# A ring of seven gather buffers, and x1 of tiles 2, 4 and 5 kept on chip

## The chip, the cores and the metric

The kernel runs on one core of one Trainium2 chip. The metric is the device time of one execution in microseconds; the kernel before took 3128.4 us (median of three runs, 3127.5 to 3134.21).

## The reference

One layer of a decoder over a prompt of 1024 tokens and eight samples of 8 tokens (64 tokens), model width 1024. Each of two halves ends in a LayerNorm:

```
x1 = LN1(alpha*x  + Mixer(x))     # recurrent, short-convolution and memory-attention heads, one output projection
y  = LN2(alpha*x1 + PEER(x1))     # 8 heads; per token and head the best 16 of 16384 experts

PEER, per token t, head h and chosen expert k:
  act = gelu(dot(x1[t], u_tab[e]));   out[t] += softmax_gate * act * v_tab[e]
```

A chosen expert is one row of u_tab and one of v_tab, 1024 floats each. For 1088 tokens times 8 heads times 16 experts that is about 140,000 pairs of rows, 8 KB each, which are gathered from device memory.

## The kernel before

**Tiles and slots.** The tokens are cut into nine tiles: eight of 128 prompt tokens and one of the 64 sample tokens. PEER runs tile after tile in 1088 numbered slots, 128 for a prompt tile and 64 for the last. One slot takes 128 rows (8 tokens times 16 experts, of one head), each with its u and its v:

- GpSimd issues one indirect DMA (L706) of 128 rows of 8 KB into buffer `n % RING` of a ring. It waits first until the slot `RING` earlier has been combined (`used`).
- TensorE copies eight token rows of x1 over the partitions (`replicate`, L984) and ScalarE takes them out of PSUM (L1204); this is once for a group of slots of the same tokens.
- VectorE takes the dot of the u half with those rows (L1654), once the gather has landed.
- ScalarE makes gelu (L1225), gate (L1229) and a 32-column weight set (L1234) from it.
- TensorE adds the weighted v half into PSUM (`combine`, L1002) and raises `used`, which sets the buffer free.

**Blocks.** The mixer runs over three blocks of tiles: 0 to 2, 3 to 5, 6 to 8. Block 0 runs in a lead before the first slot and into the first slots. The blocks after it are laid between the slots of earlier tiles by a table of steps: `PLAN` gives each engine a list of (step, block, name, argument), and after each slot `mix(n)` issues what is due at step n. Block 1 begins at step 80, block 2 at step 368. In a block, `l2` is the last part of LN1 on VectorE (its rows stand in `z_all`), `dv` on ScalarE the square root that `l2` waits for, `xt` and `xe` transpose x1 for the query projection, `wq`, `wa` and `we` make the queries, and `z` and `oq` the output projection.

**Where x1 waits for its tile.** x1 is needed in slot order, up to some 340 slots after LN1 made it. `x1_half(t, half)` names its place. It has its own layout: the right half of the columns stands with the two halves of the partitions exchanged. Tiles 6 to 8 stay in the places where LN1 wrote them. Tiles 0 to 5 use two buffers `x1b`, by `t % 2`. Of these, tiles 1 and 3 are copied there on ScalarE (`ro`, L1177 to L1179, three copies for a tile). Tiles 0, 2, 4 and 5, for which `stored(t)` is true, are stored to device memory by SyncE (`s1`, L637) and loaded again in three pieces (`load_x1`, L596 to L598), when the buffer's last tile has left as y. The tile's y is written in place over x1, and SyncE stores it (L604 to L606) in slot 28 of the next tile.

**The arena.** All large buffers are cut from one arena of 50552 columns: the ring (2048 columns a buffer), the block's zones, three windows for streamed weights, queries, keys, and `x1b` (1024 columns a buffer). In the lead, the first ring buffers hold the memory tokens' inputs, and the last two hold half of the first block's output weights `w_out`; so GpSimd waits at slot `RING - 2` for the first half of that projection (`op`, TensorE L863). Streamed weights of 512 KB come over SyncE (L571).

The order on SyncE is its program order. `past_block` on ScalarE and `xT` on SyncE wait for the x1 stores before the zones that hold x1 are written again.

Of the kernel before, what the change touches and what calls it, by code (L numbers as in the profile page):

```python
# [11 lines left out]
D = 1024  # L12
# [9 lines left out]
PH, DK, NK, TOPK = 8, 128, 128, 16  # L22
SIDES = 2 * PH
TILES = SEQ // P
RING = 8
SETS = 4
COLS = 8
HALF = D // 2
# [77 lines left out]

def stored(t):

    return t in (0, 2, 4, 5)


def stores(i, t):
# [5 lines left out]
def put(eng, step, b, name, arg=0):  # L118
    PLAN[eng].append((step, b, name, arg))
# [12 lines left out]
def plan_later_block(b):  # L132

    o = BASE[b]
    put("sp", o - 6, b, "xT")
    put("sp", o + 150, b, "ln")
    for i, (name, c) in enumerate(PROJ[b]):
        put("pe", o + 8 * i, b, "half", (name, c))
        put("pe", o + 8 * i + 4, b, name, c)
        put("act", o + 8 * i + (6 if i < 14 else 7), b, name, c)  # L140
    for c in range(CL):
        x = o + 16 + 24 * c
        put("dve", x + 9, b, "cv", c)
        put("pe", x + 15, b, "gr", c)
        put("act", x + 15, b, "sr", c)
        put("pe", x + 15, b, "gi", c)
        put("act", x + 15, b, "si", c)
        put("act", x + 16, b, "ta", c)
        put("dve", x + 18, b, "ra", c)
        put("dve", x + 20, b, "rc", c)  # L150
        put("act", x + 23, b, "sd", c)
        put("dve", x + 25, b, "re", c)
    put("dve", o + 89, b, "sh", 0)
    put("dve", o + 128, b, "sh", 1)

    def attend(r, x):
        put("dve", x + 1, b, "mx", r)
        put("act", x + 2, b, "ex", r)
        put("dve", x + 3, b, "nz", r)
        put("pe", x + 5, b, "at", r)  # L160
        put("act", x + 6, b, "tc", r)

    for r in range(ROUNDS[b]):
        x = o + 18 + 16 * r
        put("pe", x, b, "as", r)
        attend(r, x)
        put("pe", x + 8, b, "av", r)
        put("dve", x + 9, b, "ty", r)
    x = o + 140
    if b == 2:  # L170
        put("dve", o + 15, b, "q2")
        for i in range(4):
            put("pe", o + 78 + 8 * i, b, "ss", i)
            put("pe", o + 114 + 8 * i, b, "sv", i)
        put("act", o + 104, b, "cs")
        put("pe", o + 106, b, "sr4")
        attend(ROUNDS[b], o + 106)
        put("dve", o + 139, b, "ty", ROUNDS[b])
        x = o + 150
    for g, at, no in ((G_LRU, 116.5, 120), (G_MEM, 118 if b == 1 else 142, 124 if b == 1 else 145), (G_SC, 133, 136)):  # L180
        for k in GROUPS[g][1]:
            put("act", o + int(at) - 1, b, "sq", (k, 1))
        put("pe", o + at, b, "nm", (g, 1))
        put("act", o + int(at) + (3 if g == G_LRU else 2), b, "rm", (g, 1))
        put("dve", o + no, b, "no", (g, 1))
    for half in range(2):
        for kp in range(4):
            put("pe", x + 28 * half + 6 * kp, b, "oq", (half, kp))
        for ti in range(3):
            put("act", x + 28 * half + 24, b, "z", (ti, half))  # L190
    x += 56
    for ti in range(3):
        plan_norm(b, ti, x + 6 * ti)
        if stored(3 * b + ti):
            put("sp", x + 6 * ti + 6, b, "s1", ti)
        else:
            put("act", x + 14 if b == 1 else x + 6 * ti + 9, b, "ro", ti)
        for hh in range(2):
            put("pe", x + 6 * ti + 6 + hh, b, "xt", (ti, hh))
            put("act", x + 6 * ti + 7 + hh, b, "xe", (ti, hh))  # L200
    plan_queries(b, x + 21, 4)
# [160 lines left out]
def build(nc, A, O):  # L362
# [41 lines left out]
    keysT = a.take(SIDES * NK)  # L404
    onehot = a.take(4 * TOPK * TOPK)
    cand, scr = onehot[:, 0:512], onehot[:, 512:768]
    x1b = [a.take(D) for _ in range(2)]
    w_out = [ring[RING - 2][:, 0:D], ring[RING - 2][:, D:], ring[RING - 1][:, 0:D], ring[RING - 1][:, D:],
             queries[:, 8 * 4 * P:10 * 4 * P], queries[:, 10 * 4 * P:], ln2[:, 0, :], ln2[:, 1, :]]
    xrep = [a.take(D) for _ in range(2)]  # L410
# [68 lines left out]
    def x1_half(t, hf):  # L479

        if t < 6:
            return x1b[t % 2][:, hf * HALF:(hf + 1) * HALF]
        if t == TILES or hf == 0:
            return z_all[2][t - 6][:, 0:HALF]
        return turned[t - 6]
# [81 lines left out]
    def _(sp):  # L567
# [44 lines left out]
        def run(b, name, arg):  # L612
            if name == "xT":
                if b:
                    after(sp, "pe", b - 1, *(("xt", (2, 1)) if b == 1 else ("oq", (1, 3))))
                    if b == 1:
                        for i in (0, 2):
                            sp.wait_ge(st_x1[i], stores(i, 2))
                        after(sp, "act", 0, "ro", 1)
                t0, _, n_, _ = BLOCKS[b]  # L620
                for i in range(2):
                    ks = slice(i * KD // 2, (i + 1) * KD // 2)
                    load(f"xT{i}", x8(zone1, b)[:, ks, :], A["xT"][:, ks, t0:t0 + n_])
            elif name == "win":
                if arg >= WIN:
                    weight(arg)
            elif name == "kvo":
                after(sp, "dve", 0, "kc", MC - 1)
                for c_ in range(MC):
                    sp.dma_start(O["kv"][c_ * P:(c_ + 1) * P, :], kvst[:, c_, :]).then_inc(st_kv, 16)  # L630
            elif name == "zx":
                after(sp, "pe", b, "sC", CS - 1)
                load(ld_zx[arg], z_all[b][arg], A["x_tok"][3 * b + arg])
            elif name == "s1":
                t = 3 * b + arg
                after(sp, "dve", b, "l2", (arg, 1))
                sp.dma_start(O["x1"][t * P:(t + 1) * P, :], z_all[b][arg]).then_inc(st_x1[arg], 16)  # L637
            elif name == "b0":
                load_x1(0)
            elif name == "ln":  # L640
                sp.wait_ge(k_mm, scored(3 * b - 2, 3))
                load("ln", ln1, A["ln"][0:2].partition_broadcast(P))
            yield
# [25 lines left out]
        for n in range(NSLOT):  # L669
# [4 lines left out]
            t = SLOT[n][0]  # L674
# [354 lines left out]
    def _(act):  # L1029
# [5 lines left out]
        def past_block(b):  # L1035

            after(act, "dve", b - 1, "sh", CS - 1)
            for g in range(3):
                after(act, "pe", b - 1, "nm", (g, 1))
                after(act, "dve", b - 1, "no", (g, 1))  # L1040
            if b == 1:
                act.wait_ge(k_mm, scored(0, 1))
            else:
                after(act, "pe", b - 1, "xt", (2, 1))
                for i in range(3):
                    act.wait_ge(st_x1[i], stores(i, 5))

        def run(b, name, arg):
            n_, n0 = cols(b), BLOCKS[b][1]
# [100 lines left out]
            elif name == "w0":  # L1150
                k, si = arg // 4, arg % 4
                if arg == 0:
                    after(act, "dve", b, "sh", CS - 1)
                after(act, "pe", b, "w0", arg)
                ins = A_(q_of(0, k)[:, si * P:(si + 1) * P], bank[MB[arg % 3]][:, 0:P], ACT.Copy)  # L1155
            elif name in ("wa", "we"):
                k, si = arg // 4, arg % 4
                after(act, "pe", b, "wq" if name == "we" else name, arg)
                if b and si == 0:
                    act.wait_ge(k_mm, scored(3 * b - 1, k))  # L1160
                t0, t1 = (1 if (b, name) == (0, "we") else 0), (2 if b == 2 else 3)
                bk = bank[MB[arg % 3]]
                if b == 2:
                    A_(q_of(TILES, k)[:, si * NS:(si + 1) * NS], bk[:, 2 * P:2 * P + NS], ACT.Copy)
                ins = A_(q_all[:, t0:t1, k, si * P:(si + 1) * P],  # L1165
                         bk[:, 0:(t1 - t0) * P].rearrange("p (t n) -> p t n", t=t1 - t0), ACT.Copy)
            elif name == "ro":
                t, z_ = 3 * b + arg, z_all[b][arg]
                after(act, "dve", b, "l2", (arg, 1))
                if t == TILES:  # L1170
                    after(act, "pe", b, "xt", (arg, 1))
                    ins = A_(z_[HP:P, 0:HALF], z_[HP:P, HALF:], ACT.Copy)
                else:
                    if b == 1:
                        act.wait_ge(st_y, 48 * (t - 1))
                    if b < 2:
                        A_(x1_half(t, 0), z_[:, 0:HALF], ACT.Copy)  # L1177
                    A_(x1_half(t, 1)[0:HP, :], z_[HP:P, HALF:], ACT.Copy)
                    ins = A_(x1_half(t, 1)[HP:P, :], z_[0:HP, HALF:], ACT.Copy)  # L1179
            elif name == "E0":  # L1180
                softmax_exp(arg)
            elif name == "G0":
                copy_gates(arg)
            elif name == "C0":
                copy_rep(0)
# [577 lines left out]
```

## Time and profile before

| | |
|---|---|
| median of three runs | 3128.4 us (3127.5 to 3134.21) |
| the profiled execution's own time | 3130.84 us |
| its span, first to last instruction | 3129.0 us |
| busy: TensorE, VectorE, ScalarE, GpSimd | 2483.7, 2150.1, 1400.3, 1231.7 us |
| bytes moved by DMA | 1239.60 MB, of which gathers 1140.92 MB |
| mean DMA rate over the span | 396 GB/s |

The profile is one execution. Engines are PE (TensorE), PEld (its weight loads), DVE (VectorE), ACT (ScalarE), POOL (GpSimd) and SP (SyncE). A group of instructions is given by its line, its busy time, the idle time of the engine just before it, and what ended most of that. "DMA share" is the busy share of the sixteen DMA engines, taken together; it may come out a little over 1. A dot whose idle time ended by the gather's DMA began when the gather had landed, so the distance of such dots is the distance of landings.

### The profile page before, as it was taken

Reading aid. Unit: us, or ns where it says so; the run is one execution under the profiler, and the core shown is the slowest. Engines: PE = TensorE matmul, PEld = TensorE weight load, DVE = VectorE, ACT = ScalarE, POOL = GpSimd, SP = SyncE. Lnnn points to the kernel's source line nnn. Section 1 sums busy time; section 2 is a strip of 40 time slices with the busy share of each in tenths; the row PEclk is TensorE's granted clock in tenths of the full one; section 3 lists DMA queues with packets and bytes.
Section 4 is the critical chain, followed back from the end, with each engine's and each line's share of the span. In section 5 each row is a group of like instructions: output and inputs, shape, how many; then the busy total and the mean of one; then the engine's idle time right before and its main releaser. Section 6 shows DMA issues by size and latency. Waiting matters only on the chain.

```text
span 3129.0 us, 36184 instructions
## 1 busy us (share of the span) xinstructions
PE 2483.7 (79%) x10228; PEld 733.3 (23%) x10228; DVE 2150.1 (69%) x4941; ACT 1400.3 (45%) x4040; POOL 1231.7 (39%) x1092
## 2 busy tenths in 40 slices
PE   9989988889886998888878879866666766666676
PEld 5633322222221332223322213311111111100010
DVE  3675778888756577887776686676667666764554
ACT  2335455555445343554544353443334444433343
POOL 0034544454444444444334334343444343443342
PEclk9999999999897998989989979967777677776777
DMA  5369999999999999999999999999999999999997
GB/s 217 133 258 416 405 417 416 390 409 420 420 421 415 418 420 418 413 402 401 420 420 415 420 374 420 420 422 421 421 421 416 421 410 421 409 422 421 421 405 319
DMA packets 186889, 1239.60 MB, mean 396 GB/s; under 512 B 21056, under 2 KB 24384, under 8 KB 46528
## 3 DMA queue, kind: packets, MB, share of 16 engines
q0 software_dynamic: 156672, 1140.92, 88.5%
q1 hardware_dynamic: 29872, 95.84, 8.0%
q8 instruction: 82, 1.34, 0.2%
q14 instruction: 119, 0.97, 0.1%
q10 hardware_dynamic: 144, 0.52, 0.1%
HBM read 1230.03 MB, written 7.17 MB: 395 GB/s over the span
## 4 chain that ended last, share of the span: by engine, by line
issue 49%; POOL 33%; PE 8%; DMA 7%; DVE 1%; ACT 1%; POOLq 0%; SPq 0%; DVEq 0%; ACTq 0%
POOL arena L706 33%; DMA arena<-in_uv,idxT 7%; PE ps L733 2%; PE ps L1002 1%; PE ps L863 1%; PE ps L984 1%; DVE arena L1654 1%; PE ps L913 0%; POOLq L698 0%; PE ps L943 0%; PE ps L753 0%; DMA consts<-in_consts 0%; PE ps L769 0%; PE ps L797 0%; ACT wset L1234 0%
## 5 line engine op out<-in xcount | busy, mean ns | idle before, releaser
L706 POOL DMA_INDIRECT arena<-in_uv,idxT x1088 | 1231.5, 1132 | 1869.0 <-PE ps L1002 1618.7
L1654 DVE CUSTOM_DVE_ANT_0 arena<-arena 128x1024 f32<-128x1024 f32 x1088 | 1326.5, 1223 | 788.8 <-DMA arena<-in_uv,idxT 716.5
L1002 PE MATMUL ps<-arena,wset 128*32 128x512 f32 x4352 | 1370.7, 735 | 616.5 <-ACT wset L1234 614.2
L1225 ACT ACTIVATE gel<-acts 128x1 f32<-128x1 f32 x1088 | 219.1, 201 | 1292.3 <-DVE acts L1654 1290.3
L1002 PEld LDWEIGHTS ps<-arena,wset 128*32 128x32 f32 x4352 | 174.1, 118 | 1516.6 <-ACT wset L1234 1340.4
L1229 ACT ACTIVATE wt<-gel,gT 128x1 f32<-128x1 f32 x1088 | 320.5, 295 | 103.4 <-ACT gel L1225 3.7
L1234 ACT ACTIVATE wset<-arena,wt 128x32 f32<-128x32 f32 x1088 | 349.5, 321 | 36.1
L733 PE MATMUL ps<-arena 128*128 128x384 f32 (+1 forms) x768 | 308.0, 522 | 6.5 <-DMA arena<-in_xT 6.5
L913 PE MATMUL ps<-arena 128*128 128x384 f32 (+3 forms) x896 | 289.6, 452 | 0.7 <-DVE small L1430 0.7
L984 PE MATMUL ps<-arena 32*128 32x512 f32 x704 | 236.1, 752 | 3.2 <-ACT arena L1204 3.0
L913 PEld LDWEIGHTS ps<-arena 128*128 128x128 f32 x896 | 148.2, 193 | 199.7 <-issue 155.8
L1204 ACT ACTIVATE arena<-ps 128x1024 f32<-128x1024 f32 x176 | 177.3, 1007 | 31.6 <-PE ps L984 31.5
L733 PEld LDWEIGHTS ps<-arena 128*128 128x128 f32 x768 | 136.1, 199 | 230.9 <-issue 182.0
L1225 ACT ACT_TABLE_LOAD x75 | 96.2, 1283 | 11.4 <-DVE acts L1654 10.1
L984 PEld LDWEIGHTS ps<-arena 32*128 32x128 f32 x704 | 60.4, 209 | 151.7 <-issue 137.9
L884 PE MATMUL ps<-arena 128*128 128x512 f32 x160 | 92.9, 663 | 0.0
L1654 DVE DVE_READ_ACCUMULATOR2_ANT acts<- 128x1 f32 x1088 | 89.1, 82 | 0.0
L1165 ACT ACTIVATE arena<-ps 128x384 f32<-128x384 f32 (+1 forms) x48 | 20.7, 430 | 58.6 <-PE ps L913 58.6
L863 PE MATMUL ps<-arena 128*128 128x512 f32 x96 | 44.0, 615 | 1.9 <-issue 1.9
L1524 DVE MAX8 val<-ps 128x8 f32<-128x128 f32 x136 | 40.0, 294 | 7.3 <-PE ps L943 6.0
L943 PE MATMUL ps<-arena 128*128 128x128 f32 x256 | 43.4, 321 | 1.0 <-ACT arena L1155 1.0
L943 PEld LDWEIGHTS ps<-arena 128*128 128x128 f32 x256 | 36.7, 221 | 28.5 <-issue 22.7
(180 smaller groups left out, 1547.1 us busy)
## 6 DMA issues: line engine op xcount, KB each, us to landing
arena<-in_wq SPq DMA_DIRECT2D x56, 512.0 KB, 8.0
arena<-in_w_in SPq DMA_DIRECT2D x47, 512.0 KB, 7.9
arena<-in_uv,idxT POOLq DMA_INDIRECT x1088, 15.7
arena<-in_w_outs SPq DMA_DIRECT2D x24, 512.0 KB, 8.0
arena<-in_ln SPq DMA_DIRECT2D x4, 1024.0 KB, 13.5
arena<-in_xT SPq DMA_DIRECT2D x4, 768.0 KB, 19.2
out_y<-arena SPq DMA_DIRECT2D x18, 128.0 KB, 9.6
arena<-in_wkv SPq DMA_DIRECT2D x1, 2048.0 KB, 15.6
```

What stands on the lines that cost most here:

```text
L706: pool.indirect_dma_start(out=ring[n % RING], out_offset=None, in_=A["uv"], in_offset=bass.IndirectOffsetOnAxis(ap=idxT[t % 2][:, col:col ...
L733: last = mm(out_, w_[:, kk, :], x_[:, kk, :], start=kk == 0, stop=kk == KD - 1)
L884: last = mm(bank[MB[ti]], y_, w_[:, k2, :], start=k == 0, stop=k == KD - 1)
L913: last = mm(o_[:, 0:hi - lo], w_[:, k, :], x8(zone2, b)[:, k, lo:hi], start=k == 0, stop=k == KD - 1)
L943: last = mm(scores[u][:, si * NK:(si + 1) * NK], q_of(t, k)[:, si * P:(si + 1) * P], keysT[:, a_:a_ + NK], start=True, stop=True)
L984: last = mm(xr[:, hf * HALF:(hf + 1) * HALF], sel_s[lo:lo + 32, m_, :], x1_half(t, hf)[lo:lo + 32, :], start=True, stop=True)
L1002: last = mm(ps[r0:r0 + 32, hf * HALF:(hf + 1) * HALF], wset[n % SETS][:, :], v[:, hf * HALF:(hf + 1) * HALF], start=first, stop=final)
L1204: A_(xrep[g % 2], xr, ACT.Copy).then_inc(xr_cp, 1)
L1225: A_(gel[:, n % COLS:n % COLS + 1], acts[:, n % COLS:n % COLS + 1], ACT.Gelu).then_inc(gelus, 1)
L1229: A_(wt[:, n % COLS:n % COLS + 1], gel[:, n % COLS:n % COLS + 1], ACT.Copy, scale=gT[t % 2][:, col:col + 1]).then_inc(weights, 1)
L1234: A_(wset[n % SETS][:, :], masks[:, m_, :], ACT.Copy, scale=wt[:, n % COLS:n % COLS + 1]).then_inc(sets, 1)
L1654: V.tensor_tensor_reduce(out=ring[n % RING][:, 0:D], in0=ring[n % RING][:, 0:D], in1=xrep[g % 2], scale=1.0, scalar=0.0, op0=ALU.mult, op1 ...
```

## The change

The ring has seven buffers. The 2048 columns that this frees go to two more buffers for x1, so that tiles 0 to 5 use four, by `t % 4`. `stored(t)` is true for tile 0 alone: tiles 2, 4 and 5 are copied on ScalarE (`ro`) as tiles 1 and 3 were. In block 1 the copies stand at step `x + 6 * ti + 9` for each tile (285, 291 and 297; tile 3's stood at 290). Waits for stores that are gone go too. A copy of tile 4 or 5 waits until y of the tile four earlier has been stored.

```diff
-RING = 8
+RING = 7
 def stored(t):
-    return t in (0, 2, 4, 5)
+    return t == 0
 ...
         if stored(3 * b + ti):
             put("sp", x + 6 * ti + 6, b, "s1", ti)
         else:
-            put("act", x + 14 if b == 1 else x + 6 * ti + 9, b, "ro", ti)
+            put("act", x + 6 * ti + 9, b, "ro", ti)
 ...
-    x1b = [a.take(D) for _ in range(2)]
+    x1b = [a.take(D) for _ in range(4)]
 ...
         if t < 6:
-            return x1b[t % 2][:, hf * HALF:(hf + 1) * HALF]
+            return x1b[t % 4][:, hf * HALF:(hf + 1) * HALF]
 ...
                     if b == 1:
-                        for i in (0, 2):
-                            sp.wait_ge(st_x1[i], stores(i, 2))
-                        after(sp, "act", 0, "ro", 1)
+                        sp.wait_ge(st_x1[0], stores(0, 2))
+                        after(sp, "act", 0, "ro", 2)
 ...
                 after(act, "pe", b - 1, "xt", (2, 1))
-                for i in range(3):
-                    act.wait_ge(st_x1[i], stores(i, 5))
+                act.wait_ge(st_x1[0], stores(0, 5))
 ...
-                    if b == 1:
-                        act.wait_ge(st_y, 48 * (t - 1))
+                    if b == 1 and t >= 4:
+                        act.wait_ge(st_y, 48 * (t - 3))
                     if b < 2:
                         A_(x1_half(t, 0), z_[:, 0:HALF], ACT.Copy)
```

## Rows read from the trace of the kernel before

**Rows 1.** The page's slices: 40 equal parts of the span, 78.2 us each.

```profile
DMA  5369999999999999999999999999999999999997
GB/s 217 133 258 416 405 417 416 390 409 420 420 421 415 418 420 418 413 402 401 420 420 415 420 374 420 420 422 421 421 421 416 421 410 421 409 422 421 421 405 319
```

**Rows 2.** The page's costliest groups: busy, mean ns | idle before, what ended it.

```profile
L706 POOL DMA_INDIRECT arena<-in_uv,idxT x1088 | 1231.5, 1132 | 1869.0 <-PE ps L1002 1618.7
L1654 DVE CUSTOM_DVE_ANT_0 arena<-arena 128x1024 f32<-128x1024 f32 x1088 | 1326.5, 1223 | 788.8 <-DMA arena<-in_uv,idxT 716.5
...
L984 PE MATMUL ps<-arena 32*128 32x512 f32 x704 | 236.1, 752 | 3.2 <-ACT arena L1204 3.0
```

**Rows 3.** The gathers' line alone: duration in ns, first and last start, landing.

```profile
L706 POOL DMA_INDIRECT arena<-in_uv,idxT x1088: 932/937/5517, 176.2 to 3100.1; - x182
...
DMA to landing us min/median/max: 6.2/15.7/21.6
```

**Rows 4.** Stretches: length, busy time of each engine, TensorE's clock, DMA share, GB/s.

```profile
195.00:215.00 20.00, 17.32 (x123) 5.96 (x122) 12.89 (x23) 11.56 (x27) 8.20 (x7) 1.00 0.73 274
545.00:570.00 25.00, 21.73 (x144) 7.57 (x144) 24.21 (x52) 15.09 (x43) 10.33 (x9) 1.00 0.98 377
612.00:632.00 20.00, 17.20 (x109) 5.13 (x106) 14.63 (x36) 13.99 (x32) 6.34 (x6) 0.77 0.91 347
985.00:1025.00 40.00, 29.45 (x91) 6.91 (x91) 29.08 (x51) 23.39 (x61) 17.19 (x14) 0.71 1.01 409
1412.00:1426.00 14.00, 13.09 (x100) 4.57 (x98) 8.22 (x20) 7.56 (x22) 6.07 (x5) 0.78 0.82 314
1845.00:1865.00 20.00, 14.86 (x42) 3.62 (x42) 17.08 (x32) 13.78 (x36) 8.71 (x7) 0.74 0.81 299
...
666.50:984.60 318.10, 262.67 (x1011) 71.33 (x1011) 227.56 (x482) 152.41 (x429) 139.84 (x117) 0.90 1.01 420
```

**Rows 5.** Transfers of x1 (KB each, us to landing), and SyncE's longest wait in total.

```profile
scratch_x<-arena SPq DMA_DIRECT2D x4, 512.0 KB, 8.0
...
arena<-scratch_x SPq DMA_DIRECT2D x4, 256.0 KB, 10.9
arena<-scratch_x SPq DMA_DIRECT2D x8, 128.0 KB, 13.3
...
SPq L604 <- DVEq L1640: 1079.6, 8, 323.0
```

**Rows 6.** Dots in order of time, 1080 to 1089 us: start, duration, idle before.

```profile
1080.25 1.23 DVE L1654 CUSTOM_DVE_ANT_0 arena<-arena 128x1024 f32<-128x1024 f32 x1 [1.25 <-DMA arena<-in_uv,idxT]
...
1088.97 1.23 DVE L1654 CUSTOM_DVE_ANT_0 arena<-arena 128x1024 f32<-128x1024 f32 x1 [1.23 <-DMA arena<-in_uv,idxT]
```

**Rows 7.** SyncE in order of time, 1353 to 1354 us.

```profile
1353.23 0.33 SPq L571 DMA_DIRECT2D arena<-in_w_in  x1
1353.67 0.68 SPq L596 DMA_DIRECT2D arena<-scratch_x  x1
```

**Rows 8.** Dots in order of time, 1355 to 1371 us.

```profile
1355.63 1.22 DVE L1654 CUSTOM_DVE_ANT_0 arena<-arena 128x1024 f32<-128x1024 f32 x1 [1.33 <-DMA arena<-in_uv,idxT]
...
1370.12 1.22 DVE L1654 CUSTOM_DVE_ANT_0 arena<-arena 128x1024 f32<-128x1024 f32 x1 [1.17 <-DMA arena<-in_uv,idxT]
```

**Rows 9.** Dots in order of time, 1709 to 1726 us.

```profile
1709.90 1.23 DVE L1654 CUSTOM_DVE_ANT_0 arena<-arena 128x1024 f32<-128x1024 f32 x1 [1.26 <-DMA arena<-in_uv,idxT]
...
1723.36 1.23 DVE L1654 CUSTOM_DVE_ANT_0 arena<-arena 128x1024 f32<-128x1024 f32 x1 [0.61 <-DMA arena<-in_uv,idxT]
1725.85 1.23 DVE L1654 CUSTOM_DVE_ANT_0 arena<-arena 128x1024 f32<-128x1024 f32 x1 [0.65 <-DMA arena<-in_uv,idxT]
```

**Rows 10.** GpSimd in order of time, 195 to 197 us.

```profile
195.12 0.94 POOL L706 DMA_INDIRECT arena<-in_uv,idxT  x1 [11.61 <-PE ps L863]
196.36 0.94 POOL L706 DMA_INDIRECT arena<-in_uv,idxT  x1 [0.30 <-issue]
```

**Rows 11.** GpSimd and a dot in order of time, 1856 to 1870 us.

```profile
1856.00 1.84 POOL L706 DMA_INDIRECT arena<-in_uv,idxT  x1 [0.44 <-PE ps L1002]
1860.24 1.81 POOL L706 DMA_INDIRECT arena<-in_uv,idxT  x1 [2.40 <-PE ps L1002]
...
1869.78 1.23 DVE L1654 CUSTOM_DVE_ANT_0 arena<-arena 128x1024 f32<-128x1024 f32 x1
```

**Rows 12.** ScalarE's copies of tile 3, and VectorE's wait before tile 4's `l2`.

```profile
1006.30 0.61 ACT L1177 ACTIVATE arena<-arena 128x512 f32<-128x512 f32 x1
1006.92 0.63 ACT L1178 ACTIVATE arena<-arena 64x512 f32<-64x512 f32 x1
...
994.88 0.16 DVE L1506 RECIPROCAL mv<-mv 128x1 f32<-128x1 f32 x1 [3.37 <-ACT mv L1142]
```

## The prediction

> **What bounds the kernel now.** I read the page's slices first, then the costliest groups, then stretches of the span one by one. From the fourth slice (235 us) on, the sixteen DMA engines are busy nine tenths or more of nearly every slice and move 390 to 422 GB/s [rows 1]; before that runs the lead of the first block, and the first gather goes out at 176.2 us [rows 3]. The costliest groups say the same from the other side [rows 2]: GpSimd, which issues one gather for each of 1088 slots, sits idle 1869.0 us, mostly until a combine on TensorE (L1002) sets a ring buffer free, and VectorE's dot (L1654) waits 716.5 us for a gather that has not landed. Between those two waits lies the transfer itself: a gather takes 15.7 us from issue to landing in the median and 6.2 us at the least [rows 3]. In a quiet stretch dots that wait for the DMA follow each other at 1725.85 - 1723.36 = 2.49 us [rows 9]. So 15.7 / 2.49 = 6.3 of the eight buffers are in transfer or queued for it, and the other 1.7 are being used. In such a stretch no compute edit moves the time; bytes do.
>
> The stretches then show where this does not hold [rows 4]. From 666.5 to 984.6 the DMA share is 1.01. It falls to 0.73 at 195 to 215, 0.98 and 0.91 at 545 to 570 and 612 to 632, 0.82 at 1412 to 1426 and 0.81 at 1845 to 1865. There the mixer work of a block, put between the slots on VectorE, ScalarE and TensorE, holds the dots up, all eight buffers fill, and GpSimd has nothing to issue into. DMA time lost in such a dip is not made up, for the DMA has no slack after it. So the change is a trade: less to move against a shallower ring that runs dry sooner.
>
> **What goes.** Before, x1 of tiles 0, 2, 4 and 5 is stored (4 transfers of 512 KB) and loaded again (256 KB and twice 128 KB each) [rows 5]; of these only tile 0's stay, and they lie before the first gather. Three stores and three loads go, 3.1 MB. Their price I take from the spacing of the dots that wait for the DMA:
> - A 512 KB weight load alone: the dots from 1080.25 to 1088.97 are three gathers apart, 8.72 - 3 x 2.49 = 1.25 us over [rows 6].
> - Tile 4's load goes out at 1353.67, beside one weight load [rows 7]. From 1355.63 to 1370.12 are four gathers: 14.49 - 4 x 2.49 = 4.53 us over, less 1.25 for the weight, so 3.3 us for the load [rows 8].
> - Tile 5's load, again beside one weight: 1709.90 to 1723.36 is four gathers, 13.46 - 9.96 = 3.5, less 1.25, so 2.25 us [rows 9].
> - Tile 2's load (649 us, also beside one weight) I take at tile 4's price, 3.3 us. The stores move 512 KB as a weight load does: 3 x 1.25 = 3.75 us.
>
> Sum: 3.3 + 3.3 + 2.25 + 3.75 = 12.6 us. The other end is by bytes: 3.1 MB at the 420 GB/s of a full stretch [rows 4] is 7.5 us. I take 12.6: a dot waits for its whole gather, so the spacing shows what the last of the sixteen engines took, while bytes give their mean; and these spacings stand beside the very transfers that go.
>
> The Trainium skill (DMA: Bandwidth & Descriptors, Anatomy of one DMA) prices a transfer at 2.0 us fixed plus its bytes at 436 GB/s. An estimate by that page would make the removed 3.1 MB worth 7.2 us, since the fixed part overlaps here, and the sum below would come out 5.4 us higher, at about 3132. The dots' spacing of 3.3 us for 512 KB speaks against it.
>
> Nothing waits for these transfers before, so only their DMA time counts: TensorE's replicate (L984), which waits for the load, has 3.2 us of idle time in all, 3.0 of it behind ScalarE [rows 2]. SyncE loses twelve issues; its queue is in order, but it spends 1079.6 us in one wait for VectorE alone [rows 5], and the weight loads behind the dropped instructions wait for TensorE anyway. I put that at nothing.
>
> **What comes: a ring of seven.** In a full stretch one buffer less takes the queue from 6.3 gathers to 5.3, still above the 6.2 / 2.49 = 2.5 that one gather's own latency asks for, so it costs nothing there. In a dip gather n is issued when gather n+1 was. If the queue had run empty, one gather's DMA time (2.49 us) is lost; if it would have kept two or more, none. Dip by dip:
> - Head. Before, six gathers go out at once and the seventh waits for the output projection until 195.12, the eighth follows at 196.36 [rows 10]. With seven buffers w_out lies one buffer earlier, so the sixth already waits for 195.12, and the chain is one gather behind from there, with a DMA share of 0.73 to show that the queue is empty: 2.5 us.
> - 545 to 632: share 0.98, then 0.91; the use of the buffers runs late throughout, so both are one dip: 2.5 us.
> - 1845 to 1865: counted from the first, the issue at 1856.00 is gather 600 and that at 1860.24 gather 601 [rows 11]. With seven, gather 600 goes out at 1860.24 and lands at 1866.4 at the earliest. Before, gather 602's dot began at 1869.78, so gather 600 had landed two spacings earlier, by 1864.7. That is late by 1.7 us at least, and 2.5 if the engine was dry: 2.5.
> - 985 to 1025 (share 1.01, but bursty) and 1412 to 1426 (0.82): the nearest of the others; I take half a gather each, 2.5 together, with 0 and 5 as ends.
>
> Sum 10.0 us; the ends are 0 (seven always suffice) and 15 (every dip of the list whole, the double one counted twice).
>
> **ScalarE's copies.** Keeping x1 costs three copies a tile (L1177 to L1179), 0.61 + 2 x 0.63 = 1.9 us [rows 12]. Tiles 2, 4 and 5 add them (5.6 us in all), and tile 3's move five steps forward, to step 285, ahead of the square root of tile 4's LayerNorm. VectorE already waits 3.37 us for that root at 994.88 [rows 12], with dots queued behind it, so 1.9 us go on that chain. Dots there run behind landed gathers, so it costs only what makes the ring dry; half, 0.9 us. Tile 4's copies land where tile 3's stood; tile 5's and tile 2's fall on ScalarE where TensorE is the later one. Ends: 0 and 5.6. The new wait for y of tile t-4 (step 291 and 297) is long met: y of tile 0 leaves in slot 156, of tile 1 in slot 284.
>
> **Sum.** -12.6 + 10.0 + 0.9 = -1.7 us. The profiled execution took 3130.84 (span 3129.0 and 1.84 around it), 2.4 above the median of 3128.4; against the median I forecast 3126.7, say 3127. About 0.2% (6.3 us) is what a measurement of this kernel tells from no change, so this is no change.
>
> **Rivals.**
> 1. Seven are as good as eight. For it: 1.01 over long stretches and a queue of 5.3 [rows 3, 4]. Against it: the dips, where the queue is visibly short. Then -12.6, or -7.5 by bytes: 3116 to 3121. Chance 0.22.
> 2. Seven run dry in more places, slower. The mechanism is the burst itself: under traffic a gather needs more than its least 6.2 us, so a dip that eight buffers bridge with one gather left is dry with seven. Places: the stretch of tile 3 to 5's LayerNorm (985 to 1025, twice, with the copies), 1412 to 1426, the second half of 545 to 632 and the end of the head. That is five gathers, 12.5 us in place of the 2.5 taken: +10 on -1.7, 3137. It decides from some three gathers beyond my list (8 us). For it: 0.82 and 0.91 [rows 4] already with eight; against it: 0.98 and 1.01 in two of the places. Chance 0.22.
> 3. The change does less than it says: the removed transfers cost bytes only (-7.5) and the rest holds, +3.4, 3132. It stays within 0.2%. Chance 0.1.
>
> **How the numbers follow.** The forecast has 0.46. The ends -12.6 + 0 and -7.5 + 15 + 5.6 are wide; 3117 to 3137 leaves the outer parts of rivals 1 and 2, about 2 in 10. Faster by over 0.2% is rival 1, 0.22; slower is rival 2, 0.22; within is forecast and rival 3, 0.56.
>
> **What would show it.** In the changed profile: tile 0's scratch transfers alone; the weight's 1.25 us left where tile 4's and 5's loads stood; median time to landing near 15.7 - 2.5 = 13.2 us; the sixth gather at about 195 us; DMA shares below 0.73, 0.91 and 0.81 in the same dips, and 1.01 elsewhere. It is wrong if a full stretch falls below 1.01, if new dips appear, or if the dips keep their depth.

## The result and the profile after

The changed kernel takes 3138.36 us (median of 20 runs, 3133.51 to 3144.76), the kernel before 3132.61 us (20 runs). The ratio is 1.0021, with a 95% interval of 1.0014 to 1.0027: 6.6 us slower (4.4 to 8.5). The forecast was 1.7 us faster, and the time lies just outside the range of 3117 to 3137. Of the 11.4 us between the forecast's 3127 and 3138.36, 4.2 are not the change's: the kernel before took 3132.61 in these runs, where the forecast started from 3128.4. Against the kernel before, the forecast is off by 8.3 us. In the text below, microseconds of a comparison are the ratio's distance from 1 times the time of before, with the interval in brackets.

The profiled execution of the changed kernel took 3141.32 us, some 3 us more than its median; a single trace places a loss, but its size is taken from the runs. The page's slices, as [rows 1], and its two groups, as [rows 2]:

```profile
DMA  5369999999999999999999999999999999999997
GB/s 217 133 261 387 407 417 398 391 396 410 419 421 408 403 419 417 419 416 403 419 419 420 415 372 419 420 421 418 421 418 404 421 409 421 406 421 421 421 400 325
...
L705 POOL DMA_INDIRECT arena<-in_uv,idxT x1088 | 1219.4, 1121 | 1895.5 <-PE ps L1001 1643.2
L1652 DVE CUSTOM_DVE_ANT_0 arena<-arena 128x1024 f32<-128x1024 f32 x1088 | 1327.1, 1223 | 809.4 <-DMA arena<-in_uv,idxT 740.7
```

The DMA still bounds the whole. But the fourth slice fell from 416 to 387 GB/s and the seventh from 416 to 398, and the dots wait 740.7 us for gathers instead of 716.5. The gathers' line alone, as [rows 3], and the transfers of x1 that are left, as [rows 5]:

```profile
L705 POOL DMA_INDIRECT arena<-in_uv,idxT x1088: 932/939/5454, 175.4 to 3113.5; - x182
...
DMA to landing us min/median/max: 5.3/13.0/17.9
```

```profile
scratch_x<-arena SPq DMA_DIRECT2D x1, 512.0 KB, 3.2
arena<-scratch_x SPq DMA_DIRECT2D x1, 256.0 KB, 3.9
arena<-scratch_x SPq DMA_DIRECT2D x2, 128.0 KB, 4.2
```

The change does what it says: tile 0's transfers alone are left, and the time to landing fell by 2.7 us, about the 2.49 us of one gather: the queue is one gather shorter. The stretches of [rows 4] in the changed kernel, at the times where the same slots now stand (length, busy time of each engine, TensorE's clock, DMA share, GB/s):

```profile
195.00:215.00 20.00, 17.47 (x114) 6.06 (x112) 11.67 (x22) 9.41 (x22) 6.29 (x5) 0.83 0.68 261
300.00:345.00 45.00, 45.00 (x219) 17.68 (x218) 31.43 (x85) 19.18 (x56) 18.25 (x15) 1.00 0.96 375
515.00:535.00 20.00, 19.77 (x72) 6.46 (x68) 13.44 (x31) 9.03 (x28) 13.00 (x9) 1.00 0.85 345
553.00:578.00 25.00, 22.27 (x148) 7.71 (x148) 24.17 (x51) 15.15 (x43) 10.86 (x9) 1.00 0.93 353
620.00:640.00 20.00, 17.30 (x112) 5.93 (x114) 14.37 (x36) 13.54 (x32) 7.56 (x7) 0.83 0.80 307
722.00:737.00 15.00, 12.95 (x48) 4.22 (x47) 11.98 (x20) 10.67 (x32) 7.83 (x6) 1.00 0.99 384
995.00:1035.00 40.00, 28.20 (x82) 6.69 (x84) 28.06 (x48) 24.40 (x61) 15.35 (x13) 0.70 0.97 383
1418.00:1432.00 14.00, 11.69 (x102) 3.87 (x102) 9.98 (x23) 8.52 (x26) 6.36 (x5) 0.92 0.91 332
1850.00:1870.00 20.00, 15.65 (x112) 4.37 (x110) 17.60 (x36) 14.45 (x37) 8.10 (x8) 0.74 0.89 324
676.00:994.00 318.00, 256.85 (x1014) 69.62 (x1012) 229.40 (x488) 154.53 (x433) 141.26 (x118) 0.93 1.01 417
1900.00:2470.00 570.00, 419.01 (x1688) 96.56 (x1686) 389.61 (x900) 234.19 (x744) 234.85 (x220) 0.78 1.01 418
```

And the stretches of before that [rows 4] does not have, for the new dips:

```profile
300.00:340.00 40.00, 40.00 (x197) 14.78 (x197) 29.98 (x82) 16.33 (x47) 18.37 (x13) 1.00 0.98 385
510.00:530.00 20.00, 19.67 (x72) 6.61 (x72) 16.56 (x44) 11.19 (x33) 10.69 (x9) 1.00 1.00 405
715.00:729.00 14.00, 14.00 (x48) 4.52 (x45) 9.94 (x14) 8.39 (x27) 6.29 (x5) 0.88 1.01 419
```

Of the known dips two are deeper (0.91 to 0.80, 0.98 to 0.93) and the two late ones are not (0.82 to 0.91, 0.81 to 0.89). Three places that were full before are dips now: 515 to 535 (1.00 to 0.85), 722 to 737 (419 to 384 GB/s), and 995 to 1035 (1.01 to 0.97). The long full stretches are as they were.

The share of one stretch in one trace is a rough measure: with eight buffers at work, the traces of the experiments show 0.66 to 0.93 from 195 to 215 and 0.82 to 1.01 from 1412 to 1426. So the 0.73 and 0.68 of the first row say nothing. Which of these dips cost time, the dots show further down.

### The profile page after: what moved, and what is told of

Its sections match the earlier page's. It is cut to its first block, busy times and chain, and to the rows that moved or that the text cites. A ratio compares the mean times of both kernels' runs of the same rounds, so it can differ in the third digit from the quotient of the medians.

```text
span 3139.5 us, 36178 instructions
## 1 busy us (share of the span) xinstructions
PE 2479.3 (79%) x10228; PEld 729.9 (23%) x10228; DVE 2150.6 (69%) x4941; ACT 1407.5 (45%) x4049; POOL 1219.6 (39%) x1092
## 4 chain that ended last, share of the span: by engine, by line
issue 50%; POOL 34%; PE 8%; DMA 5%; DVE 1%; ACT 0%; POOLq 0%; SPq 0%; DVEq 0%; ACTq 0%
POOL arena L705 34%; DMA arena<-in_uv,idxT 5%; PE ps L732 2%; PE ps L862 1%; PE ps L1001 1%; PE ps L983 1%; DVE arena L1652 1%; POOLq L697 0%; PE ps L912 0%; PE ps L942 0%; PE ps L752 0%; DMA consts<-in_consts 0%; PE ps L768 0%; PE ps L777 0%; PE ps L841 0%
## 5 line engine op out<-in xcount | busy, mean ns | idle before, releaser
L1652 DVE CUSTOM_DVE_ANT_0 arena<-arena 128x1024 f32<-128x1024 f32 x1088 | 1327.1, 1223 | 809.4 <-DMA arena<-in_uv,idxT 740.7
L1223 ACT ACT_TABLE_LOAD x75 | 96.2, 1283 | 11.4 <-DVE acts L1652 10.1
```

Of the source, the lines that this page charges most:

```text
L1223: A_(gel[:, n % COLS:n % COLS + 1], acts[:, n % COLS:n % COLS + 1], ACT.Gelu).then_inc(gelus, 1)
L1652: V.tensor_tensor_reduce(out=ring[n % RING][:, 0:D], in0=ring[n % RING][:, 0:D], in1=xrep[g % 2], scale=1.0, scalar=0.0, op0=ALU.mult, op1 ...
```

## The experiments

Twelve kernels, each timed against the kernel before on the same chip. Theory A is that seven buffers run dry in more places than the prediction listed; theory B is that the ring costs what the prediction summed and the transfers were worth less.

**The ring alone.** `RING = 8` becomes `RING = 7` in the kernel before.

> The kernel before with a ring of seven and nothing else: x1 of tiles 2, 4 and 5 still goes out and comes back. Theory A (seven buffers run dry in many more places than the prediction listed): 17 to 22 us slower, ratio 1.0055 to 1.007, with new lateness at the head, at 510 to 560, 550 to 632, 720, 990 and 1850 us. Theory B (the ring costs the 10 us that the prediction summed, and the dropped transfers were worth less than 12.6): 10 us slower, ratio 1.003, with lateness in the three listed dips only.

Measured: ratio 1.0043 (1.0029 to 1.0056), 13.5 us slower (9.1 to 17.5). This is between A's 17 and B's 10, and the interval takes in both.

**A ring of six.** `RING = 6` in the kernel before.

> The kernel before with a ring of six and nothing else. A ring of seven cost 13.4 us. Theory A (a buffer less makes every burst of mixer work dry that it did not make dry before, so the loss grows faster than the depth falls): 30 to 45 us slower than before, ratio 1.010 to 1.014. Theory that each buffer costs the same, one gather in each of a fixed list of dips: 27 us, ratio 1.0086. Quiet stretches (2000 to 3000 us) unchanged by both.

Measured: ratio 1.0121 (1.0106 to 1.0137), 37.9 us slower (33.2 to 42.9). The second buffer costs 24.4 us where the first cost 13.5: the loss grows faster than the depth falls, as in A, though the two intervals leave little room for it. The slices of the ring of six, below, fall in many places ([rows 1]: 416, 390, 409 and 420 in the seventh to tenth), and not in the last third:

```profile
GB/s 216 130 255 410 407 416 379 377 394 406 406 420 401 421 419 413 399 399 388 414 415 421 415 366 420 420 411 421 421 417 404 421 406 413 419 421 421 420 406 337
```

The traces show new places too: from dot 285 to dot 475 a ring of six takes 542.2 us, where rings of eight and of seven with the same transfers take 531.2 to 533.7.

**The transfers alone, ring of eight and of seven.**

```diff
-                sp.dma_start(O["x1"][t * P:(t + 1) * P, :], z_all[b][arg]).then_inc(st_x1[arg], 16)
+                if t == 0:
+                    sp.dma_start(O["x1"][t * P:(t + 1) * P, :], z_all[b][arg]).then_inc(st_x1[arg], 16)
 ...
-                load_x1(x1_at[n])
+                pass
 ...
+                else:   # replicate, t in (2, 4, 5)
+                    pe.wait_ge(st_y, 48 * (t - 1))
```

> The kernel before with its ring of eight; the stores and loads of x1 of tiles 2, 4 and 5 are left out, and no copies take their place, so x1 of these tiles is the stale content of the buffer. Theory A: the dropped transfers are worth what the dots' spacing showed, 11 to 13 us faster, ratio 0.996. Theory B: worth 4 to 7.5 us, ratio 0.998.

> The same with a ring of seven: the change without its copies on ScalarE (x1 of tiles 2, 4 and 5 is stale, tile 3's copies stand at step 290 as before). Theory A: ring and transfers make the whole, copies cost 2 us or less, so 4 to 8 us slower than before, ratio 1.0015 to 1.0025, as the change itself. A third theory (the copies and tile 3's earlier step are what cost): 2 us faster to no change, ratio 0.9993 to 1.0.

Measured: with eight buffers 0.9971 (0.9959 to 0.9983), 9.1 us faster (5.3 to 12.8); with seven 1.0022 (1.0013 to 1.0031), 6.9 us slower (4.1 to 9.7). So the transfers are worth 9.1 us under a ring of eight and, taken from the ring of seven's 13.5, 6.6 under a ring of seven (some 5 either way, an estimate from the two intervals). The second kernel is the change without its copies and without tile 3's earlier step, and it is as slow as the change (6.6 us): the copies cost nothing that can be measured, to some 3.5 us either way, and the third theory falls.

**The wait at the head.** Gather 5 waits for the output projection in a ring of eight.

```diff
-            if n == RING - 2:
+            if n == RING - 3:
```

> The kernel before, ring of eight, but the sixth gather already waits for the output projection, as with a ring of seven. The prediction put 2.5 us on that wait. Theory A: it is the depth of the ring after it and not the wait that costs at the head: no change, within 1 us. Theory of the prediction: 2.5 us slower, ratio 1.0008, one gather behind from 195 us on.

Measured: 0.9999 (0.999 to 1.0008). No cost of the wait shows (-0.3 us, -3.1 to 2.5), and the prediction's 2.5 us for it lies at the very end of the interval.

**Seven of eight buffers in one part of the slots.** GpSimd waits for the combine seven slots back in these slots alone.

```diff
-            if n >= RING:
-                pool.wait_ge(used, n - RING + 1)
+            depth = 7 if n < 64 else RING     # or 100 <= n < 240, 270 <= n < 620, n >= 640
+            if n >= depth:
+                pool.wait_ge(used, n - depth + 1)
```

> The kernel before with its eight buffers, but GpSimd uses only seven of them in slots below 64 (it waits for the combine seven slots back). The ring of seven everywhere cost 13.4 us. By the prediction's list the head is worth 2.5 us. By the traces of the rings of seven (landings 2.6 to 8 us later at slot 64) it is worth about 5.

> Seven of the eight buffers in slots 100 to 239 alone (about 480 to 870 us). By the prediction's list 2.5 us, one dip. By the trace of the ring of seven some 7 us: dry at slots 113 to 130, again at 153 to 160 and at 187, with TensorE and VectorE behind landed gathers and caught up between.

> Seven of the eight buffers in slots 270 to 619 alone (about 950 to 1910 us). By the prediction's list 5 us (two half dips and one whole). By the traces 2 to 5 us: slots 286 to 292 and 590 to 604.

> Seven of the eight buffers from slot 640 on (the quiet 1180 us at the end). If a shallower queue costs nothing where nothing makes it dry: no change, within 1.5 us. If it costs a little everywhere: 3 us or more slower.

| slots | by the prediction's list, us | measured, us |
|---|---|---|
| below 64 | 2.5 | 3.8 (0.9 to 6.6) |
| 100 to 239 | 2.5 | 5.0 (2.2 to 7.8) |
| 270 to 619 | 5.0 | 4.7 (1.9 to 7.5) |
| 640 on | 0 | 1.9 (-0.9 to 5.0) |
| sum | 10.0 | 15.4 |

The sum, which leaves out 86 slots between the parts, agrees with the 13.5 of a ring of seven everywhere. The last part is not clear of nothing. Each interval takes in the list's number, so the parts alone do not say where the list was short.

**Made bursts.** VectorE is held up at eight quiet slots, with a ring of eight and of seven.

```diff
+            if n in (660, 710, 760, 810, 860, 910, 960, 1010):
+                for _ in range(22):
+                    link(V.bn_stats(bst1[:, 0:6], ln2[:, 0, 0:HALF]))
```

> The kernel before (ring of eight) with VectorE held up by some 20 us at each of eight quiet slots (660, 710, ... 1010: 22 linked statistics of 512 columns, their results unused). A made burst. The queue holds some 6.3 gathers, 15.7 us, so each stall should cost what goes beyond that and the restart: 5 to 12 us each, 40 to 100 us in all.

> The same eight stalls with a ring of seven. If a dip that runs dry costs exactly one gather more for one buffer less, this is 8 x 2.49 = 20 us beyond the ring of seven's own 13.4 us: 33 us slower than the stalled ring of eight. If a dry dip costs more than a gather (refill, restart), 45 us or more; if less, 20.

Measured: 1.0178 (1.0162 to 1.0194), 55.7 us or 7.0 a stall, with eight; 1.028 (1.0264 to 1.0296), 87.7 us, with seven. The difference is 32.0 us; less the ring's own 13.5 it is 18.5 us, 2.3 a stall (some 1 either way, an estimate from the intervals), near the 2.49 of one gather. Each stall was some 16 us long and not 20: so far apart are the end of one dot and the start of the next. A stretch with one stall in the ring of eight, the next without one, and the one with the same stall in the ring of seven (three answers, columns as above):

```profile
2286.00:2336.00 50.00, 27.37 (x154) 6.52 (x156) 39.77 (x72) 16.88 (x59) 19.59 (x18) 0.71 0.87 354
2336.00:2386.00 50.00, 33.79 (x154) 5.81 (x156) 41.45 (x102) 21.68 (x65) 19.97 (x21) 0.70 1.01 422
```

```profile
2308.00:2358.00 50.00, 23.49 (x80) 4.52 (x80) 38.25 (x77) 15.62 (x54) 18.59 (x17) 0.72 0.85 348
```

A stall of 16 us takes the share of its stretch from 1.01 to 0.87, and one buffer less to 0.85; nothing of it is won back after.

**All of x1 on chip with a ring of eight.** Full computation. Tile 2 goes to the third weight window, which streamed weights then no longer use; tile 5 to columns of the zones that the last block, with 320 tokens, leaves free. The edit is shown in part, against the changed kernel.

```diff
+        if t == 5:
+            return (zone1, zone2)[hf][:, KD * 320:KD * 384]
         if t < 6:
-            return x1b[t % 4][:, hf * HALF:(hf + 1) * HALF]
+            return (x1b[0], x1b[1], win[2], x1b[0], x1b[1])[t][:, hf * HALF:(hf + 1) * HALF]
 ...
-            put("act", x + 6 * ti + 9, b, "ro", ti)
+            put("act", o + 286 if ti == 2 else x + 6 * ti + 9, b, "ro", ti)
 ...
-            put("act", x + 10, 0, "ro", ti)
+            put("act", x + 10 if ti == 1 else 64, 0, "ro", ti)
```

> A ring of eight with x1 of tiles 1 to 5 on chip: tile 2 in the third weight window, which streamed weights leave after the first block's first queries; tiles 3 and 4 in x1b; tile 5 in the 512 unused columns at the ends of both zones of the last block, copied at step 366. The full computation. If the ring's depth is the whole of the loss and the dropped transfers the whole of the gain (left out without copies they gave 9.1 us), 6 to 10 us faster than before, ratio 0.997 to 0.998. If two weight windows or the copies cost what the ring cost, no change or slower.

Measured: 0.9975 (0.9965 to 0.9985), 7.8 us faster than before (4.7 to 11), median 3123.92 us of 9 runs. It has all the change's copies, those of tiles 2 and 5 at later steps, and is within noise of the 9.1 us without copies, so copies are not what cost. It beats both kernels. Its gathers' row in the page, and TensorE's wait for the two windows:

```profile
arena<-in_uv,idxT POOLq DMA_INDIRECT x1088, 15.7
```

```profile
PE ps L744 <- DMA arena<-in_w_in: 16.8, 6, 5.4
```

The time to landing is that of before, 15.7 us: the queue is as long. TensorE now waits 16.8 us for weights, six times, which it did not before; 7.8 us are won all the same. Whether more lies in this wait is not shown.

## Why the prediction was wrong

The sum said -12.6 + 10.0 + 0.9 = -1.7 us. The runs say -9.1 for the transfers, +13.5 for the ring, +2.5 for both together beyond their sum (6.9 - 13.5 + 9.1), and -0.3 for the copies: +6.6. Each of the two large terms lies inside its own interval, and the 2.5 and the -0.3 are not clear of nothing. What is clear of noise is the whole and, narrowly, that under a ring of seven the transfers were worth less than 12.6.

**Two steps failed, both to the change's favour: "What goes", 12.6 us where 6.6 were measured in a ring of seven, and "dip by dip", 10.0 us where 13.5 were measured.** The first makes 6.0 of the 8.3 us between forecast and result, the second 3.5; the copies, 0.9 in the sum, give 1.2 back.

**Dip by dip.** The list was made from DMA shares with eight buffers, and these show only where eight are already too few. Where depth costs is seen when the fourteen traces are laid side by side: the time from the start of one dot to the start of another, in microseconds. A run that uses seven buffers only in some slots counts as seven in those slots and as eight in the others. Each trace is one execution, so only ranges that lie apart are read.

| dots | eight buffers | seven | six | in the list |
|---|---|---|---|---|
| 48 to 64 | 39.9 to 43.2 | 44.6 to 45.7 | 46.9 | 2.5, placed at 195 us |
| 112 to 116 | 14.0 to 14.1 | 15.9 to 17.2, once 14.0 | 19.6 | nothing |
| 155 to 160 | 7.1 to 8.1 | 10.3 to 10.5 | 12.7 | 2.5 |
| 285 to 295 | 27.7 to 28.7 | 27.8 to 28.7 | 28.0 | part of 2.5 |
| 430 to 445 | 37.7 to 39.8 | 36.8 to 39.9 | 38.8 | part of 2.5 |
| 590 to 605 | 35.1 to 36.8 | 37.3 to 38.1 | 41.5 | 2.5 |

Dots 285 to 295 leave out the two kernels that copy more tiles there, with 31.1 (seven buffers) and 30.7 (eight). For the third row, the dots 155 and 160 before and then in the changed kernel:

```profile
639.85 1.22 DVE L1654 CUSTOM_DVE_ANT_0 arena<-arena 128x1024 f32<-128x1024 f32 x1
...
647.19 1.22 DVE L1654 CUSTOM_DVE_ANT_0 arena<-arena 128x1024 f32<-128x1024 f32 x1 [0.22 <-DMA arena<-in_uv,idxT]
```

```profile
647.75 1.21 DVE L1652 CUSTOM_DVE_ANT_0 arena<-arena 128x1024 f32<-128x1024 f32 x1
...
658.05 1.23 DVE L1652 CUSTOM_DVE_ANT_0 arena<-arena 128x1024 f32<-128x1024 f32 x1 [1.30 <-DMA arena<-in_uv,idxT]
```

So four places cost about a gather each: 3.6, 2.5 (without the trace of 14.0), 2.8 and 2.3 us between the means, 11.2 in all. The head's loss comes some 150 us later than the list had it, the place at 112 to 116 is not in the list, and 985 to 1025 and 1412 to 1426, half a gather each in the list, cost nothing. That the list's 10.0 is as near as it is was partly luck: 2.5 for places that cost nothing stand against 2.5 for one that it missed. The rest of the 13.5 is not placed, and its interval takes in 11.2. The dip that the changed kernel shows at 995 to 1035 belongs to the copies: rings of seven without them do not have its delay.

**The place that was not in the list** is an issue that takes long. GpSimd's gathers take 0.94 us to issue in the median, but [rows 3] gave a longest of 5517 ns, at gather 182, and the prediction passed over it. Before, there was another at gather 115; in the changed kernel it is gather 114 (GpSimd in order of time: start, duration, idle before):

```profile
509.33 4.31 POOL L706 DMA_INDIRECT arena<-in_uv,idxT  x1 [3.27 <-PE ps L1002]
```

```profile
513.75 5.45 POOL L705 DMA_INDIRECT arena<-in_uv,idxT  x1 [1.55 <-PE ps L1001]
519.51 1.17 POOL L705 DMA_INDIRECT arena<-in_uv,idxT  x1 [0.30 <-issue]
```

and the dots 112, 113, 114 and 116 of the changed kernel:

```profile
517.18 1.21 DVE L1652 CUSTOM_DVE_ANT_0 arena<-arena 128x1024 f32<-128x1024 f32 x1
518.65 1.23 DVE L1652 CUSTOM_DVE_ANT_0 arena<-arena 128x1024 f32<-128x1024 f32 x1 [0.25 <-DMA arena<-in_uv,idxT]
524.52 1.23 DVE L1652 CUSTOM_DVE_ANT_0 arena<-arena 128x1024 f32<-128x1024 f32 x1 [4.63 <-DMA arena<-in_uv,idxT]
...
534.35 1.22 DVE L1652 CUSTOM_DVE_ANT_0 arena<-arena 128x1024 f32<-128x1024 f32 x1 [0.28 <-DVE arena L1351]
```

Two dots that waited for their gathers are 5.87 us apart, 3.4 over the 2.49. The longer queue covers such an issue: in the ring of eight without the transfers it took as long, and dots 112 and 116 are no further apart than before:

```profile
509.49 5.46 POOL L706 DMA_INDIRECT arena<-in_uv,idxT  x1 [3.26 <-PE ps L1005]
```

```profile
512.91 1.21 DVE L1656 CUSTOM_DVE_ANT_0 arena<-arena 128x1024 f32<-128x1024 f32 x1
...
527.04 1.23 DVE L1656 CUSTOM_DVE_ANT_0 arena<-arena 128x1024 f32<-128x1024 f32 x1 [0.28 <-DVE arena L1355]
```

And in the stalled ring of seven gather 114 took 1.92 us to issue, and there too the two dots are 14.0 us apart:

```profile
509.99 1.92 POOL L706 DMA_INDIRECT arena<-in_uv,idxT  x1 [1.55 <-PE ps L1002]
```

```profile
513.53 1.23 DVE L1654 CUSTOM_DVE_ANT_0 arena<-arena 128x1024 f32<-128x1024 f32 x1
...
527.54 1.23 DVE L1654 CUSTOM_DVE_ANT_0 arena<-arena 128x1024 f32<-128x1024 f32 x1 [0.28 <-DVE arena L1353]
```

So the loss needs both, the long issue and the short queue.

**A late gather's price is not shown to be wrong.** The prediction took the least time from issue to landing, 6.2 us. Gather 188 of the changed kernel seems to speak against it (GpSimd's issues and the dots of gathers 187 and 188):

```profile
721.38 0.94 POOL L705 DMA_INDIRECT arena<-in_uv,idxT  x1 [1.56 <-PE ps L1001]
725.97 1.89 POOL L705 DMA_INDIRECT arena<-in_uv,idxT  x1 [3.65 <-PE ps L1001]
```

```profile
731.47 1.23 DVE L1652 CUSTOM_DVE_ANT_0 arena<-arena 128x1024 f32<-128x1024 f32 x1
735.57 1.22 DVE L1652 CUSTOM_DVE_ANT_0 arena<-arena 128x1024 f32<-128x1024 f32 x1 [0.40 <-DMA arena<-in_uv,idxT]
```

It goes out at 725.97, 3.65 us after GpSimd began to wait for a buffer, and its dot begins 9.6 us later. But gather 187 had not landed when 188 went out, and a weight load of 512 KB went out 0.6 us after it. The dot waited 0.40 us, and the two dots are 4.10 us apart where all other traces have 3.95: the dip at 722 to 737 cost next to nothing. In the made bursts, where a gather goes out to an empty queue, the time is the prediction's: 5.4 to 6.6 us to landing in the cases that the traces show. Here gather 968 of the stalled ring of seven, its issue and its dot, 6.05 us apart:

```profile
2878.35 1.01 POOL L706 DMA_INDIRECT arena<-in_uv,idxT  x1 [16.13 <-PE ps L1002]
```

```profile
2884.40 1.23 DVE L1654 CUSTOM_DVE_ANT_0 arena<-arena 128x1024 f32<-128x1024 f32 x1 [2.41 <-DMA arena<-in_uv,idxT]
```

**Rival 2** stood on record with a chance of 0.22, and its time, 3137, is near. Its direction held, and one of its places, the end of the head. But its sum was 20.0 for the ring and -12.6 for the transfers, where 13.5 and -6.6 were measured; 985 to 1025 and 1412 to 1426, three of its five gathers, cost the ring nothing, and its mechanism, a gather that needs longer under traffic, is not shown to be what cost. That its time is near is luck. Rival 3, transfers worth their bytes alone (7.5 us), is nearer for that term, and had the ring at 10.0.

**What goes, 12.6 us: too high by 3.5 at eight buffers, by 6.0 at seven,** though 12.6 is inside the first interval. The transfers of tiles 4 and 5 had nearly their price. At tile 5's load only the weight is left (dots of gathers 543 and 546):

```profile
1717.33 1.23 DVE L1652 CUSTOM_DVE_ANT_0 arena<-arena 128x1024 f32<-128x1024 f32 x1 [1.24 <-DMA arena<-in_uv,idxT]
...
1726.08 1.22 DVE L1652 CUSTOM_DVE_ANT_0 arena<-arena 128x1024 f32<-128x1024 f32 x1 [1.26 <-DMA arena<-in_uv,idxT]
```

Three gathers in 8.75 us are 1.28 over 3 x 2.49, as [rows 6] gave for a weight alone; gather 543 was 7.4 us later than before [rows 9], and gather 547, four dots on, 5.2: 2.2 us won back, as forecast. With eight buffers, the traces without the transfers are shorter by 2.3 us from dot 285 to 400 (the stores of tiles 4 and 5, 2.5 in the sum), by 2.7 from 400 to 475 (tile 4's load, 3.3) and by 2.2 from 500 to 590: 7.2 of 8.05. The runs' 9.1 then leaves 1.9 for tile 2, whose store and load were put at 4.55. They lie before dot 240, where traces of eight buffers with all transfers differ by 5.6 us (678.7 to 684.3 from dot 0), so no trace shows it. Why tile 2's would be worth less stays open, and so does whether a ring of seven really gets less from the same transfers than a ring of eight; that DMA time saved is idle time where GpSimd waits for a buffer is argued, not shown. The bytes' price, 7.5 us, and the estimate of 7.2 by the Trainium skill (DMA: Bandwidth & Descriptors, Anatomy of one DMA) lie in the intervals too; the runs do not tell them from 9.1 or 6.6. That section's formula is for DMAs that GpSimd issues, and these went over SyncE.

**The rest.** The head: dearer (3.8 for 2.5, not clear of noise), and no cost of the sixth gather's wait shows. The late dips: 4.7 for 5.0, but in the traces all of it that shows lies at 590 to 605. One gather for one buffer in a dry dip: right, 2.3 us in the made bursts. Full stretches untouched: right, 1.01 in both. ScalarE's copies at 0.9 us: the runs cannot tell that from 0; in the changed kernel's one trace, dots 285 to 400 take 2.0 us more than in the same kernel without them. Of its own signs of being wrong one came, a new dip; and 0.81 was to fall and did not. Two rows were misread without touching the sum: one slice between the fourth and the last has 374 GB/s [rows 1], not 390 or more, and SyncE's 1079.6 us are eight waits [rows 5]. The chances: 0.56 on no change beyond 0.2% and 0.22 on slower; the result stands at 0.21%, on the edge.

## What to carry to other kernels

A ring's depth is not judged by whether the queue is full on the average, nor by the places where it is empty now: find the places where little is left in it, a single slow issue among them. Here a buffer less cost about one transfer in every burst that it made dry, and with six buffers more places ran dry than with seven (0, 13.5, 37.9 us for eight, seven, six). And price what is dropped by a run without it before trading depth for it. Where bytes can be saved only by giving up depth, look first for space that another stage leaves unused: with it the same saving gave 7.8 us.

## What the hardware showed that was not expected

One or two of 1088 gathers took 2.8 to 5.5 us to issue on GpSimd instead of 0.94, in all fourteen traces, at slots 113 to 115 and 181 to 183; what they wait for isn't shown. In the changed kernel the DMA share of 0.99 from 722 to 737 stands beside a pause of landings: a mean over sixteen engines need not show that a gather is late. Why it was late there isn't shown.
